# Marking the empty rows of a mixture-of-experts gather and leaving them unfetched

## What was changed

The list is built of 1024 minus the token's number instead of the token's number, and turned back when it is copied out of the matmul's bank. A slot without a token, whose sum is 0, so becomes 1024. The gather of `experts` gets a bound of 575, past which an index is not fetched and raises no error: its row of `xg` keeps what it held. The list of `more_experts` is clamped to 575, and its gather is as before.

```diff
+NO_TOKEN = 1024
@@ route
+        mf = place(NMORE, np_=RB)
...
-                pool.iota(tok, pattern=[[P, NT]], base=0, channel_multiplier=1,
+                pool.iota(tok, pattern=[[-P, NT]], base=NO_TOKEN, channel_multiplier=-1,
                           allow_small_or_imprecise_dtypes=True).then_inc(made, 1)
...
                 v.wait_ge(listed, 1)
-                v.tensor_copy(rt, bank[0][:, 0:NPAIR])
-                v.tensor_copy(rt_more[:, 0:NMORE:2], bank[0][0:RB, NPAIR:NPAIR + (NMORE + 1) // 2])
-                link(v.tensor_copy(rt_more[:, 1:NMORE:2], bank[0][RB:P, NPAIR:NPAIR + NMORE // 2]))
+                v.tensor_scalar(rt, bank[0][:, 0:NPAIR], -1.0, float(NO_TOKEN), ALU.mult, ALU.add)
+                v.tensor_scalar(mf[:, 0:NMORE:2], bank[0][0:RB, NPAIR:NPAIR + (NMORE + 1) // 2], -1.0, float(NO_TOKEN), ALU.mult, ALU.add)
+                link(v.tensor_scalar(mf[:, 1:NMORE:2], bank[0][RB:P, NPAIR:NPAIR + NMORE // 2], -1.0, float(NO_TOKEN), ALU.mult, ALU.add))
+                link(v.tensor_scalar(rt_more, mf, float(TOK - 1), None, ALU.min))
@@ experts
         xg, xgT, y = place(D), place(KT, P), place(D)
+        assert D <= NT * 2 * P
...
                     pool.indirect_dma_start(out=xg, out_offset=None, in_=x_dram,
-                                            in_offset=bass.IndirectOffsetOnAxis(ap=idx[q][:, 0:1], axis=0)).then_inc(x_in, 16)
+                                            in_offset=bass.IndirectOffsetOnAxis(ap=idx[q][:, 0:1], axis=0),
+                                            bounds_check=TOK - 1, oob_is_err=False).then_inc(x_in, 16)
```

## The computation

```python
e_id = g_sel * EXPERTS_PER_GROUP + e_loc            # two experts for each token
# sort the (token, expert) pairs by expert, pad each expert's rows to whole blocks
row_tok = jnp.zeros((n_rows,), jnp.int32).at[dest].set(tok_s)
row_w = jnp.zeros((n_rows,), jnp.float32).at[dest].set(w_s)

def expert_block(args):
    e, toks = args
    gate, up = jnp.split(xt[toks] @ w_gate_up[e], 2, axis=-1)   # 1024 -> 2 x 256
    return (jax.nn.silu(gate) * up) @ w_down[e]                 # 256 -> 1024

out = jnp.zeros((T, shp[-1]), x.dtype).at[row_tok].add(yb * row_w[:, None])
```

## Baseline

| what | value |
|---|---|
| median of 3 runs | 2636.73 us (2631.91 to 2637.66) |
| the profiled execution | 2633.0 us, span 2631.2 us |
| TensorE busy | 2201.7 us, 84% |
| VectorE busy | 1328.7 us, 50% |
| ScalarE busy | 1136.9 us, 43% |
| GpSimd busy | 212.6 us, 8% |
| moved by DMA | 551.70 MB, mean 210 GB/s |
| queue q0 (GpSimd's gathers): packets, MB | 25952, 228.60 |
| gathers of activations, L1352 | 32, each from 128 rows |

### Its profile

How to read it: one execution, slowest core, us unless ns; L and a number is a source line. 1 busy time by engine, 2 the same in 40 slices (tenths; PEclk the granted TensorE clock), 3 DMA queues, 4 the chain that set the end, 5 groups by cost and what they waited for, 6 DMA issues and landing times. The chain is left out here.

```text
span 2631.2 us, 34092 instructions
## 1 busy us (share of the span) xinstructions
PE 2201.7 (84%) x12473; PEld 1521.3 (58%) x12473; DVE 1328.7 (50%) x2481; ACT 1136.9 (43%) x2224; POOL 212.6 (8%) x280
## 2 busy tenths in 40 slices
PE   5899998999988969947985598688899998859871
PEld 4677776888876846843332488644356665633320
DVE  4766666666646984441111722467745656431115
ACT  5687877778752215320000422145555555200102
POOL 1111100111100000000001000000022220000001
PEclk9999999999998879968998698779999999969986
DMA  7744544445441624088998632100087774479995
GB/s 241 262 190 181 211 164 196 196 187 204 175 133 43 82 89 174 8 358 357 424 423 346 248 123 78 41 1 1 1 338 271 286 254 172 179 290 426 423 426 185
DMA packets 111000, 551.70 MB, mean 210 GB/s; under 512 B 35632, under 2 KB 43824, under 8 KB 75888
## 3 DMA queue, kind: packets, MB, share of 16 engines
q1 hardware_dynamic: 74592, 298.01, 30.3%
q0 software_dynamic: 25952, 228.60, 22.5%
q10 hardware_dynamic: 10320, 23.26, 2.4%
HBM read 506.93 MB, written 46.97 MB: 211 GB/s over the span
## 5 line engine op out<-in xcount | busy, mean ns | idle before, releaser
L1918 ACT COPY cc_rows<-cc_bank 64x512 f32<-64x512 f32 x512 | 297.9, 582 | 167.0 <-PE cc_bank L1823 133.1
L1886 PE MATMUL cc_bank<-cc_hi,cc_w_hi 128*128 128x512 f32 x768 | 330.9, 431 | 4.7 <-ACT cc_hid L1936 4.7
L1886 PE MATMUL cc_bank<-cc_hi,cc_w_lo 128*128 128x512 f32 x768 | 305.8, 398 | 0.0
L1375 PE MATMUL moe_bank<-arena 128*64 128x512 f32 x1024 | 239.7, 622 | 28.8 <-DMA arena<-in_moe_w_gate_up 25.9
L1823 PE MATMUL cc_bank<-all_ident,cc_raw 128*128 128x128 f32 x1024 | 158.7, 279 | 45.2 <-DMA cc_raw<-in_cache_cmp_kv,cc_idx 27.2
L1375 PEld LDWEIGHTS moe_bank<-arena 128*64 128x64 f32 x1024 | 84.6, 144 | 178.8 <-issue 145.1
L1823 PEld LDWEIGHTS cc_bank<-all_ident,cc_raw 128*128 128x128 f32 x1024 | 129.2, 143 | 84.9 <-issue 54.6
L1886 PEld LDWEIGHTS cc_bank<-cc_hi,cc_w_lo 128*128 128x128 f32 x768 | 146.3, 190 | 34.6
L1886 PEld LDWEIGHTS cc_bank<-cc_hi,cc_w_hi 128*128 128x128 f32 x768 | 147.1, 192 | 32.5 <-issue 12.0
L1886 PE MATMUL cc_bank<-cc_lo_a,cc_w_hi 128*128 128x512 f32 x384 | 151.9, 396 | 0.0
L1886 PE MATMUL cc_bank<-cc_lo_b,cc_w_hi 128*128 128x512 f32 x384 | 151.4, 394 | 0.0
(11 more groups left out here) (498 smaller groups left out, 4415.7 us busy)
## 6 DMA issues: line engine op xcount, KB each, us to landing
arena<-in_moe_w_gate_up SPq DMA_DIRECT2D x64, 2048.0 KB, 29.6
arena<-in_moe_w_down SPq DMA_DIRECT2D x64, 1024.0 KB, 31.0
y_rows<-arena ACTq DMA_DIRECT2D x32, 512.0 KB, 9.9
arena<-in_cache_win_kv SPq DMA_DIRECT2D x8, 1024.0 KB
out_s_win<-in_cache_win_kv SPq DMA_DIRECT2D x8, 1008.0 KB
arena<-in_kv_w SPq DMA_DIRECT2D x3, 2048.0 KB, 11.3
y_rows<-cc_hid SPq DMA_DIRECT2D x1, 4352.0 KB, 48.7
arena<-in_b_w_qg SPq DMA_DIRECT2D x1, 4288.0 KB, 24.0
```

Source lines behind the costliest of these rows:

```text
L1375: ins = pe.matmul(BG[q][r, :], xgT[:, k, r], weights.gate_up[j % RING][e][:, k, :], start=(k == 0), stop=(k == KT - 1))
L1886: ins = pe.matmul(BM[n][:, :], w[:, var, sp_, P * m:P * m + P], (lo[r] if x is lo else x[:, r])[:, var, :, :], start=(sp_ == 0 and i == 0) ...
L1918: ins = nc.scalar.copy(dst, src)
```

## Expected

The prediction took the DMA engines to set the pace in the experts stage; 2636.7 us before, minus 14 us of unread rows, plus 0.4 us of routing, gave about 2623 us, with a range of 2611 to 2639 us.

## On the chip

Run time stayed within half a per cent, down by 0.41%.

The changed kernel takes 2626.43 us (median of 7 runs, 2619.58 to 2627.19); beside it the kernel before took 2637.09 us (median of 7, 2631.91 to 2639.49). The ratio is 0.9959, with a 95% interval of 0.9948 to 0.9969: 10.8 us faster, between 8 and 14 us. The profiled execution took 2626.43 us, with a span of 2624.6 us.

What follows compares the result with a forecast made beforehand.

Steps and rivals of the forecast that it cites:

- the engines bound the stage: Experts stage, once per layer: DMA engines set the pace, share 0.97 at 405 GB/s and 0.94 at 390 GB/s.
- a marked row moves nothing: Gathers in experts: 896 rows of 4 KB need not be read, 3.67 MB a layer, 9.1 and 9.4 us.
- The prediction's way to a slower kernel: Gathers: skipped rows keep descriptor and queue turn, bound lengthens GpSimd's 0.96 us by half; about 2653 us; slower, chance 0.12.
- 7 us a layer, 14 us in all: Experts stages: the time counted as saved by rows not read, out of 9.1 and 9.4 us of DMA time.
- 0.4 us for the routing: Routing before the first gather: one more dependent instruction, about 0.2 us a layer; the three copies stay at about 0.17 us.
- the last pairs would run after the last weights have landed: End of each experts stage: the reason for counting 7 us a layer instead of 9.1 and 9.4 us.
- the gain would fit into TensorE's waits for gathers and gate-up weights: First experts stretch: 14 us fits into TensorE's waits, 22.3 us for gathered activations plus 7.7 us for gate-up weights.
- the landing of the gathers should shorten: Gathers in experts: landing, 10.8 us at the median, gets shorter; not added, as the weights' queue becomes the last wait.

## Review

### Why the prediction was right, and where its steps missed

The main cause of the 10.8 us: the experts stages keep the DMA engines full, mostly with weights, and the padding rows were 7.33 MB of other traffic in them. Without these bytes the last weights land earlier and the stages end earlier, by 5.9 us in layer 0 and 5.1 us in layer 1.

That the engines bound the stage was a step of the prediction, and it was right. The middle of layer 1's stage, 2372 to 2542 us, before the change:

```profile
2372.00:2542.00 170.00, 150.22 (x706) 62.66 (x702) 28.99 (x49) 16.29 (x37) 13.73 (x24) 0.97 1.01 425
```

The columns are the stretch, its length, busy time and count for TensorE, its weight loads, VectorE, ScalarE and GpSimd, then TensorE's granted clock, the engines' share and GB/s. With nearly all gathered rows of the layer skipped, the same stretch reads:

```profile
2372.00:2542.00 170.00, 153.53 (x734) 65.38 (x730) 31.23 (x52) 17.46 (x39) 14.37 (x24) 0.99 1.01 424
```

The engines are as full as before, and TensorE gets through 734 matmuls in place of 706. That kernel skipped 8.32 MB in layer 1, counted from the kernel before, and its stage there was 18.2 us shorter; 8.32 MB at 425 GB/s are 19.6 us. It doesn't matter whose bytes go: with the gathers untouched and 7.34 MB of stores left out of layer 1, that layer's stage was 17.0 us shorter, 2.0 us of it because the last store, which the next stage waits for, was smaller. By the Trainium skill, "DMA: Bandwidth & Descriptors", section "Issuing engines are not separate DMA queues", transfers started by different engines all run on the same 16 DMA engines and interleave. These runs agree: with the stores of ScalarE's queue cut, TensorE's waits for the gate-up weights of SyncE's queue fell from 13.8 to 1.2 us. The same page has 435 GB/s as the ceiling of the ports into SBUF ("Where 436 GB/s comes from"); the trace shows 425 over these 170 us.

That a marked row moves nothing was right in bytes (228.60 to 221.27 MB, as counted), and wrong if read to the letter: the number of packets stayed at 25952, and 1792 of them became small. The prediction's way to a slower kernel, that a skipped row keeps its place in the queue and the bound lengthens each gather by half, is half real. The packet is kept, and the bound costs 53 ns, not half of 0.96 us; with the bound put in alone the kernel took 1.0008 [0.9999, 1.0017] of the time before.

The size was the step that missed, by a little. The prediction counted 7 us a layer, 14 us in all, and 0.4 us for the routing. The stages gave 10.9 us. The routing was priced about right: from its first conversion of the list to the first gather it was 1.96 and 1.95 us before and is 2.24 us in both layers now, 0.6 us in all.

The 7 us came from 9.1 and 9.4 us of bytes, discounted because the last pairs would run after the last weights have landed. That reason does not hold. The last gather of layer 0 starts at 1391.9 us before the change, while the engines are full, so no saved row falls behind the last weights, and even the last pair's gate-up matmuls wait for their weights. They are, before and after the change, in layer 0

```profile
1414.17 9.44 PE L1375 MATMUL moe_bank<-arena 128*64 128x512 f32 x32 [4.37 <-DMA arena<-in_moe_w_gate_up]
1409.83 8.79 PE L1380 MATMUL moe_bank<-arena 128*64 128x512 f32 x32 [2.46 <-DMA arena<-in_moe_w_gate_up]
```

and in layer 1

```profile
2563.48 7.09 PE L1375 MATMUL moe_bank<-arena 128*64 128x512 f32 x32 [1.09 <-DMA arena<-in_moe_w_gate_up]
2555.11 9.68 PE L1380 MATMUL moe_bank<-arena 128*64 128x512 f32 x32 [4.03 <-DMA arena<-in_moe_w_gate_up]
```

So it was luck that a discount for a wrong reason brought the sum nearer. At 425 GB/s, 3.67 MB are 8.6 us a layer, and less came. One reason can be read at the other end of the stage, in the changed kernel's stretches of 10 us in layer 0:

```profile
1190.00:1200.00 10.00, 7.32 (x26) 3.44 (x28) 1.29 (x2) 0.00 (x0) 1.19 (x2) 0.58 0.46 177
1200.00:1210.00 10.00, 9.45 (x50) 4.17 (x48) 2.39 (x4) 1.34 (x3) 1.19 (x2) 1.00 0.55 202
1210.00:1220.00 10.00, 8.08 (x44) 3.73 (x42) 1.71 (x4) 0.76 (x2) 0.39 (x2) 1.00 0.99 409
```

From 1190 to 1210 us the ring of four pairs of weights is loaded, its first buffers are only coming free, and the engines are half idle (before: 0.48 and 0.65). Three of the 16 gathers start by 1210 us, and bytes saved ahead of an idle time of the engines only make it longer. An estimate from these rows is 13/16 of 8.6 us, 7.0 us, less the 0.4 to 0.7 us that the bound adds a layer: 6.3 to 6.6 us, beside 5.9 and 5.1 us measured. The prediction left out the start and the bound. In layer 1 most of the rest lies behind the last weights: counted from the layer's first gather, the last pair's gate-up matmuls start 6.5 us sooner than before, and 1.4 us are lost again by the end of the stage. These matmuls took 9.68 us in place of 7.09, after a wait of 4.03 us in place of 1.09; the granted clock was 0.66 in 2552 to 2562 us of the changed kernel, and 1.00 in 2562 to 2572 us of the kernel before. In layer 0 the same matmuls start 5.4 us sooner. No run isolated any of these shares.

The prediction also said that the gain would fit into TensorE's waits for gathers and gate-up weights, and that the landing of the gathers should shorten. The landing did not shorten (10.8 to 10.9 us). The waits shrank in one layer only. In layer 1 those for gathers fell from 15.8 to 13.9 us and those for gate-up weights from 13.8 to 10.5:

```profile
L1380 PE MATMUL moe_bank<-arena 128*64 128x512 f32 x512 | 121.7, 630 | 12.0 <-DMA arena<-in_moe_w_gate_up 10.5 <-DVE arena L1425 1.5
L1369 PE MATMUL moe_bank<-all_ident,arena 128*128 128x128 f32 x128 | 19.1, 294 | 14.1 <-DMA arena<-x,arena 13.9
```

Together that is 5.2 us, beside the 5.1 us that the stage lost. In layer 0, over the whole stage, the waits for gathers rose from 22.3 to 23.5 us and those for weights fell from 12.1 to 10.9, nothing together; there TensorE's busy time fell instead, from 205.47 to 199.75 us, with a mean granted clock of 0.94 against 0.91.

The clock is no rival cause. In layer 1 of the same two traces TensorE is busy for 205.22 in place of 204.23 us, and that stage is 5.1 us shorter all the same. And in another execution of the same layer 0 code (the kernel that skips nearly all rows in layer 1) TensorE was busy for 203.20 us, its waits for gathers and weights were 22.5 and 8.8 us in place of 23.5 and 10.9, and the stage took 250.14 us against 249.88. When the engines set the pace, what the clock takes from TensorE it gives back in waits.

The other reason that could have stood behind the gain has fallen. With the padding slots pointed at 128 distinct rows, and fetched, the kernel took 0.9997 [0.9988, 1.0006] of the time before: the common row 0 had cost nothing.

### What to carry to other kernels

Where the DMA share is 1.0 over a stage, price a saved byte at the stage's full rate, whoever moves it, and take that as an upper estimate: here 8.32 MB of gathers gave 18.2 us of 19.6, 7.34 MB of stores 17.0 of 17.3, and the 3.67 MB a layer of this change 5.9 and 5.1 of 8.6. Leave out the transfers that run ahead of idle stretches of the engines; here those are the ones at the start, before the ring of buffers has to be refilled. Don't look for the gain in the latency of the transfer that was made smaller: nearly empty gathers still took 10.0 us to land. Don't look for it in one wait either: which of TensorE's waits shrinks, or whether its busy time does, differed from layer to layer and from run to run at the same length of the stage. Measure the length of the stage between two fixed events. Here the stores of rows that no token reads are the same kind of traffic as the fetches were; leaving out only those was not tried.

### What the runs showed of the hardware that was not expected

- A row that fails the bound of an indirect gather is still a packet: 25952 packets before and after, 1792 more of them under 512 B, and 7.33 MB fewer.
- Gathers that fetch almost nothing land in 10.0 us at the median while weights fill the engines, against 10.8 us with 44% of the rows skipped in the same layer; the shortest took 2.2 us, against 4.4.
- Reading one 4 KB row 896 times in a layer costs the same as reading distinct rows: stages of 255.73 and 255.57 us.
- The bound lengthens the gather's instruction from 962 to 1015 ns, whether rows are skipped or not.
- In a stage with the engines full, TensorE's waits can trade against each other: the bound alone raised those for gathers in layer 1 from 15.8 to 21.9 us and lowered those for weights from 13.8 to 9.2, and the stage took 250.84 us against 250.41.
